# The rows of the weight units lie 4352 bytes apart in memory instead of 4096

## The chip, the cores and the metric

The kernel runs on one Trainium2 chip, as one program on 8 cores. Each core has its own copies of its inputs, and the cores exchange nothing. The time is the device time of the slowest core, in microseconds (us); lower is better. Cores 0 to 3 are one die, cores 4 to 7 the other. Cores are also looked at here in neighbouring pairs: 0 and 1, 2 and 3, and so on.

## The reference: one step of a hybrid decoder layer

One layer is computed for a prompt of 256 tokens and for 8 samples of 8 tokens each, all in float32, with shared weights:

```python
z = rmsnorm(x, g_attn) @ w_in                     # 2048 -> GLA q,k,v,r; FoX q,k,v,f; two gates
o_gla = gla_chunked(gq, gk, gv, log_a, s0)        # 4 heads of gated linear attention
o_fox = fox_prompt(...) or fox_sample(...)        # 8 heads; the samples also read a paged cache
merged = sigmoid(gate_a) * (o_gla @ w_pa) + sigmoid(gate_b) * (o_fox @ w_pb)
x = x + merged @ w_o
h = rmsnorm(x, g_ffn)
y = rmsnorm(x + (silu(h @ w_gate) * (h @ w_up)) @ w_down, g_final)   # 2048 -> 5632 -> 2048
```

Beside y, the keys, values, forget values and GLA states are outputs.

## The kernel before

Each core takes one sample (8 tokens) and 32 of the prompt's 256 tokens, 40 tokens in all, through the whole layer, and reads all weights for it. For the keys and values of the other prompt tokens it works on all 256. Few tokens stand against many weights, so the traffic from memory is what the kernel is built around.

All large weights are cut ahead of time, on the host, into **units** of 128 rows (one for each SBUF partition) by `WIDTH` = 1024 floats: 4096 bytes a row, 512 KB a unit. `_tiles` and `_blocks` do the cutting, `_lay_out` joins the units to the arrays `w_key`, `w_gq`, `w_gla`, `w_fox`, `w_gates`, `w_pa`, `w_pb`, `w_out`, `w_gate_up` and `w_down`. In each array row follows row and unit follows unit without a gap.

`PLAN` is a fixed list of 488 units in the order of their use: first the projections of `w_in` mixed with the attention (units 0 to 175 with `w_pa`), then `w_pb` and `w_out` (to unit 223), then for each of 11 blocks of the feed-forward 16 units of `w_gate_up` and 8 of `w_down`. `source(u)` names the place of unit u in memory. SyncE (SP) issues one DMA a unit, in the order of `PLAN`, into a ring of `RAW` = 16 slots of the SBUF tile `weights_raw`; the DMA of unit u waits until TensorE is done with unit u - 16:

```python
def load(u):
    if u >= RAW:
        sp.wait_ge(on["units_done"], u - RAW + 1)
    sp.dma_start(raw[:, u % RAW, :], source(u)).then_inc(landed[u % RAW], 16)
```

TensorE waits for `landed[u % RAW]` of a unit, does its matmuls (lines 955 and 958, two helpers for all of them) and raises `units_done`. VectorE, ScalarE and GpSimd turn finished sums into the next inputs. SP's queue holds, ahead of the units, four DMAs of `xT` (128 rows of 4224 bytes each, 16896 bytes apart in memory) and one of `w_narrow`. ScalarE's queue carries `rules`, `gains` and `x_tokens`, GpSimd's the cache, the state and most outputs.

Of the kernel before, what the change touches and what calls it, by code (L numbers as in the profile page):

```python
# [14 lines left out]
P = 128  # L15
# [6 lines left out]
GH, DK, DV = 4, 128, 256  # L22
FH, DH = 8, 128
# [17 lines left out]
WIDTH = 1024  # L41
# [13 lines left out]


RAW = 16
HALF = P // 2
PAIR = HALF + MINE
WIDE = BLOCK // 2  # L60


J_GQ, J_FQ, J_R = 0, 1, 3
J_GATE_A = J_R + 2
J_GATE_B = J_GATE_A + NBLOCK
J_PA = J_GATE_B + NBLOCK
J_PB = J_PA + NBLOCK
J_OUT = J_PB + NBLOCK
J_FFN = J_OUT + NBLOCK
# [151 lines left out]
def hybrid_step(nc, xT, x_tokens, page_rows, row_in_page, cache_kT, cache_v, cache_lf, state_gla, g_final, gains_in, rules_in, a2_in, w_narrow,  # L221
                w_key, w_gq, w_gla, w_fox, w_gates, w_pa, w_pb, w_out, w_gate_up, w_down, y_out, kT, v_prompt, v_sample, lfT, state_s, state_p):
    def source(u):
        kind, n, i = PLAN[u]
        if kind == "down":
            return w_down[8 * n + i]
        if kind == "key":
            return w_key[2 * n + i] if n < GH else w_fox[2 * (n - GH) + i]
        if kind == "gv":
            return w_gla[8 * n + i]  # L230
        if kind == "fv":
            return w_fox[2 * FH + 8 * n + i]
        if n < J_FQ:
            return w_gq[i]
        if n < J_R:
            return w_fox[2 * FH + 16 + 8 * (n - J_FQ) + i]
        if n < J_GATE_A:
            return w_gla[16 + 8 * (n - J_R) + i]
        if n < J_PA:
            return w_gates[8 * (n - J_GATE_A) + i]  # L240
        if n < J_PB:
            return w_pa[4 * (n - J_PA) + i]
        if n < J_OUT:
            return w_pb[4 * (n - J_PB) + i]
        if n < J_FFN:
            return w_out[8 * (n - J_OUT) + i]
        return w_gate_up[8 * (n - J_FFN) + i]

    with ExitStack() as ctx:
        def sb(name, shape, dt=F32):  # L250
            return ctx.enter_context(nc.sbuf_tensor(name, shape, dt))
# [3 lines left out]

        raw = sb("weights_raw", [P, RAW, WIDTH])
        x_in = sb("x_in", [P, KT, T])
# [106 lines left out]
        def bank(b, a=0, n=512, rows=P):  # L364
            return psum[0:rows, b, a:a + n]

        def bank3(b, a, m, n, rows=P):
            return psum[0:rows, b, a:a + m * n].rearrange("p (m n) -> p m n", m=m)

        def turned():  # L370

            return bank3(TURN, 0, TILES, HALF)[:, :, 0:MINE]

        def sums_of(b, s, n=MINE):
            return psum[HALF * s:HALF * s + n, b, 0:WIDE]

# [12 lines left out]
        on = {name: ctx.enter_context(nc.semaphore(name)) for name in SIGNALS}  # L389
        landed = [ctx.enter_context(nc.semaphore(f"weights_landed_{s}")) for s in range(RAW)]  # L390

# [3 lines left out]
        def _(sp):  # L395
# [6 lines that stand above are left out]
# [73 lines left out]
        def _(act):  # L475
# [81 lines left out]
            def fox(u, g):  # L557
# [11 lines left out]
                if u == FV_END[g] + 1:  # L569
                    act.wait_ge(on["units_done"], FV_END[g] + 1)  # L570
                    act.activation(moved[0:HALF, :], psum[HALF:P, g, :], ACT.Copy, scale=rstd_tok[HALF:P, 4:5]).then_inc(on["fv_moved"], 1)
                    act.activation(o_fox[:, 2 * g, :], bank(HEADS[g], 0, DH), ACT.Copy)
# [98 lines left out]
        def _(dve):  # L671
            steps = [0]

            def link(instruction):
                steps[0] += 1
                instruction.then_inc(on["vector_steps"], 1)
                dve.wait_ge(on["vector_steps"], steps[0])
# [82 lines left out]
            def gla(u):  # L760
# [17 lines left out]
                for n in range(2):  # L778
                    if u == GV_END[n] + 1:
# [4 lines left out]
                        if n == 0:  # L784
                            link(dve.tensor_copy(state_end[:, :], psum[HALF:P, MORE, 0:DV]))
                            dve.tensor_tensor(state_end[:, :], psum[0:HALF, MORE, 0:DV], state_end[:, :], ALU.add).then_inc(on["gv_read"], 1)
                        else:
# [165 lines left out]
        def _(pe):  # L953
# [26 lines left out]
            def multiply(u):  # L980
                kind, n, i = PLAN[u]
                pe.wait_ge(landed[u % RAW], 16 * (u // RAW + 1))

# [310 lines left out]
    return [w[:, c:c + BLOCK][:, order].reshape(n, 2, P, BLOCK).transpose(0, 2, 1, 3).reshape(n, P, WIDTH) for c in columns]  # L1294


def _by_halves(x):

    out = np.zeros((PAIR, NBLOCK, 2, P), np.float32)
    tiles = x.reshape(-1, NBLOCK, 2, 2, P)  # L1300
    for s in range(2):
        out[HALF * s:HALF * s + MINE] = tiles[:, :, :, s, :]
    return out.reshape(PAIR, NBLOCK, WIDE)
# [47 lines left out]
def _lay_out(inputs):  # L1351
    a = {name: np.asarray(v) for name, v in inputs.items()}
    w_in = a["w_in"][0]
    whole = [BLOCK * m for m in range(NBLOCK)]
    join = np.concatenate
    narrow = np.zeros((D, 32), np.float32)
    narrow[:, 0:RANK] = w_in[:, GA1:GA1 + RANK]
    narrow[:, RANK:RANK + FH] = w_in[:, FF:FF + FH]
    gate, up = (_blocks(a[name][0], [BLOCK * b for b in range(FB)]) for name in ("w_gate", "w_up"))
    down = a["w_down"][0].reshape(FB, 2, 2, P, NBLOCK, TILES, P)[..., SPLIT, :].transpose(0, 4, 1, 3, 2, 5, 6)  # L1360
    shared = {
        "row_in_page": np.arange(P, dtype=np.int32).reshape(P, 1),
        "cache_kT": a["cache_k"][0].transpose(0, 3, 2, 1).reshape(POOL * DH, FH * PAGE),
        "cache_v": a["cache_v"][0].reshape(POOL * PAGE, FH * DH),
        "g_final": _by_halves(np.broadcast_to(a["g_final"], (MINE, D))),
        "cache_lf": a["cache_lf"][0].reshape(POOL * PAGE, FH),
        "w_narrow": narrow.reshape(KT, P, 32).transpose(1, 0, 2),
        "w_fox": join(_tiles(w_in, [FK + DH * h for h in range(FH)]) + _blocks(w_in, [FV, FV + BLOCK], False) + _blocks(w_in, [FQ, FQ + BLOCK])),
        "w_gates": join(_blocks(w_in, [GATE_A + c for c in whole] + [GATE_B + c for c in whole])),
        "w_pb": join(_blocks(a["w_pb"][0], whole)),  # L1370
        "w_out": join(_blocks(a["w_o"][0], whole)),
        "w_gate_up": join([t for pair in zip(gate, up) for t in pair]),
        "w_down": down.reshape(8 * FB, P, WIDTH),
    }
    shared = {n: np.ascontiguousarray(v) for n, v in shared.items()}
    turns = []
    for core in range(CORES):

        heads = [(core // 2 + i) % GH for i in range(GH)]
        wide = np.array([DV * h + c for h in heads for c in range(DV)])  # L1380
        thin = np.array([DK * h + c for h in heads for c in range(DK)])
        if core % 2:
            thin[0:DK] = np.roll(thin[0:DK], ZDK)
        gains = np.zeros((P, G_ALL), np.float32)
        for at, g in ((G_ATTN, a["g_attn"]), (G_FFN, a["g_ffn"]), (G_FINAL, a["g_final"]), (G_GLA, a["g_gla_norm"][0][wide])):
            g = g.reshape(-1, P)
            gains[:, at:at + g.shape[0]] = g.transpose(1, 0)
        gains[32:32 + FH, B_FOX] = a["b_fox_f"].reshape(FH)
        for j in range(4):
            for r in range(RANK):  # L1390
                gains[32 * j + r, G_JOIN + r] = 1.0
            for h in range(FH):
                gains[32 * j + RANK + h, G_JOIN + 32 + h] = 1.0
        turns.append({
            "gains": gains,
            "a2": join([a["w_gla_a2"][0][:, thin], a["b_gla_a"][:, thin]]),
            "w_key": join(_tiles(w_in[:, GK + thin], [DK * h for h in range(GH)])),
            "w_gq": join(_blocks(w_in[:, GQ + thin], [0])),
            "w_gla": turns[-1]["w_gla"] if core % 2 else join(_blocks(w_in[:, GV + wide], [0, BLOCK], False) + _blocks(w_in[:, GR + wide], [0, BLOCK])),
            "w_pa": turns[-1]["w_pa"] if core % 2 else join(_blocks(a["w_pa"][0][wide, :], whole)),  # L1400
        })
        turns[-1] = {n: np.ascontiguousarray(v) for n, v in turns[-1].items()}
    maps, positions = [], []
    for core in range(CORES):
        position, rules = _rules(core)
        positions.append(position)
        x = join([a["x_sample"][core], a["x_prompt"][0][position]])
        heads = [(core // 2 + i) % GH for i in range(GH)]
        state = a["state_gla"][0, core][heads]
        if core % 2:  # L1410
            state[0] = np.roll(state[0], ZDK, axis=0)
        own = {
            "x_tokens": _by_halves(x[0:MINE]),
            "xT": x.reshape(T, KT, P).transpose(2, 1, 0),
            "page_rows": np.repeat(a["page_table"][core:core + 1], P, axis=0),
            "state_gla": state.transpose(1, 0, 2),
            "rules": rules,
        }
        maps.append({**{n: np.ascontiguousarray(v) for n, v in own.items()}, **shared, **turns[core]})
    return maps  # L1420
# [46 lines left out]
```

## Time and profile before

| | |
|---|---|
| time, median of 3 runs | 821.02 us (819.55 to 821.43) |
| the profiled execution's own time | 821.37 us |
| its span (slowest core, core 2) | 819.0 us |
| spans of the 8 cores | 816.9 to 819.0 us |
| moved by DMA on core 2 | 265.14 MB, 324 GB/s over the span |
| busy: TensorE, its weight loads, VectorE, ScalarE, GpSimd | 81%, 41%, 10%, 7%, 2% |

The time is the span and 2.4 us around it. The profile is of one execution and, where no core is named, of core 2. In its strips a digit is a slice of the span, in tenths of busy time. The DMA share is the mean over a core's 16 DMA engines; in short windows it can come out a little over 1, since a packet counts whole where it starts. A packet of a unit is one row of 4096 bytes; packets under 512 bytes on the same queue are the increments of semaphores.

### The profile page before, as it was taken

Reading aid. Unit: us, or ns where it says so; the run is one execution under the profiler, and the core shown is the slowest. Engines: PE = TensorE matmul, PEld = TensorE weight load, DVE = VectorE, ACT = ScalarE, POOL = GpSimd, SP = SyncE. Lnnn points to the kernel's source line nnn. Section 1 sums busy time; section 2 is a strip of 40 time slices with the busy share of each in tenths; the row PEclk is TensorE's granted clock in tenths of the full one; section 3 lists DMA queues with packets and bytes.
Section 4 is the critical chain, followed back from the end, with each engine's and each line's share of the span. In section 5 each row is a group of like instructions: output and inputs, shape, how many; then the busy total and the mean of one; then the engine's idle time right before and its main releaser. Section 6 shows DMA issues by size and latency. Waiting matters only on the chain.

```text
span 819.0 us, 11031 instructions; the slowest of 8 cores (816.9 to 819.0 us)
## 1 busy us (share of the span) xinstructions
PE 667.4 (81%) x4969; PEld 338.1 (41%) x4969; DVE 84.8 (10%) x187; ACT 60.4 (7%) x145; POOL 15.2 (2%) x29
## 2 busy tenths in 40 slices
PE   4999999999999999988878766666666666676665
PEld 3756765576676655532323222222222222222221
DVE  4213121121302200100000000000000000000002
ACT  4131010000100101000100000000000000000001
POOL 2200000000000000000000000000000000000000
PEclk9999999999999998888878999999999999999999
DMA  8999999999999999999999999999999999999994
GB/s 263 330 338 325 337 320 316 302 324 331 338 324 341 324 332 329 333 331 327 336 321 346 317 343 330 335 344 316 345 319 339 322 336 328 338 340 323 336 324 152
DMA packets 73021, 265.14 MB, mean 324 GB/s; under 512 B 8462, under 2 KB 8462, under 8 KB 72847
## 3 DMA queue, kind: packets, MB, share of 16 engines
q1 hardware_dynamic: 71109, 258.52, 95.6%
q0 software_dynamic: 1344, 4.01, 1.4%
q10 hardware_dynamic: 522, 1.91, 0.7%
q8 instruction: 39, 0.64, 0.3%
q14 instruction: 7, 0.06, 0.0%
HBM read 263.06 MB, written 1.34 MB: 323 GB/s over the span
## 4 chain that ended last, share of the span: by engine, by line
DMA 59%; PE 37%; SPq 3%; issue 0%; ACT 0%; DVE 0%; DVEq 0%
PE banks L955 36%; DMA weights_raw<-in_w_gate_up 26%; DMA weights_raw<-in_w_down 25%; DMA weights_raw<-in_w_out 5%; DMA weights_raw<-in_w_fox 3%; SPq L400 3%; PE banks L958 1%; SPq L403 0%; ACT y L644 0%; ACT y L636 0%; SPq L404 0%; DVE resid L907 0%; ACT rms L491 0%; ACT rms L490 0%; DVE rms L915 0%
## 5 line engine op out<-in xcount | busy, mean ns | idle before, releaser
L955 PE MATMUL banks<-weights_raw,area 128*40 128x256 f32 x2368 | 329.1, 404 | 131.9 <-DMA weights_raw<-in_w_gate_up 84.8
L955 PEld LDWEIGHTS banks<-weights_raw,area 128*40 128x40 f32 x2368 | 125.5, 120 | 329.9 <-DMA weights_raw<-in_w_gate_up 168.8
L955 PE MATMUL banks<-weights_raw,x_in 128*40 128x256 f32 (+2 forms) x1024 | 132.5, 432 | 1.2 <-DMA weights_raw<-in_w_fox 1.2
L955 PE MATMUL banks<-x_in,weights_raw 128*128 128x264 f32 x384 | 92.8, 401 | 10.5 <-DMA weights_raw<-in_w_key 10.5
L955 PEld LDWEIGHTS banks<-x_in,weights_raw 128*128 128x128 f32 x384 | 74.4, 197 | 27.6 <-DMA weights_raw<-in_w_key 11.2
L955 PEld LDWEIGHTS banks<-weights_raw,x_in 128*40 128x40 f32 (+2 forms) x1024 | 55.2, 116 | 45.1 <-issue 10.2
L857 DVE SCALAR_TENSOR_TENSOR y<-banks,rms,y 104x256 f32<-104x256 f32 x11 | 5.3, 483 | 385.7 <-PE banks L955 385.7
L955 PE MATMUL banks<-weights_raw,y 128*32 128x128 f32 (+2 forms) x416 | 30.7, 329 | 0.0
L955 PEld LDWEIGHTS banks<-weights_raw,y 128*32 128x32 f32 (+1 forms) x416 | 16.6, 117 | 21.4 <-issue 17.4
L613 ACT ACTIVATE y<-banks,rms 104x256 f32<-104x256 f32 x11 | 5.2, 474 | 213.0 <-PE banks L955 213.0
L955 PE MATMUL banks<-weights_raw,fox_in 128*40 128x256 f32 x128 | 17.6, 438 | 0.0
L955 PE MATMUL banks<-weights_raw,gla_in 128*40 128x256 f32 x128 | 17.5, 413 | 0.0
L627 ACT ACTIVATE area<-banks 128x160 f32<-128x160 f32 x11 | 3.3, 304 | 171.7 <-PE banks L958 171.7
L955 PE MATMUL banks<-probs_t,x_tok 128*128 128x256 f32 x64 | 16.0, 392 | 0.0
L864 DVE RECIPROCAL gates<-exps 104x256 f32<-104x256 f32 x8 | 14.0, 1753 | 0.3
L955 PEld LDWEIGHTS banks<-probs_t,x_tok 128*128 128x128 f32 x64 | 11.5, 189 | 4.5 <-issue 3.2
L955 PE MATMUL banks<-mix,x_tok 128*128 128x192 f32 x64 | 12.5, 339 | 0.0
L955 PEld LDWEIGHTS banks<-weights_raw,fox_in 128*40 128x40 f32 x128 | 8.6, 132 | 7.6 <-issue 0.5
L955 PEld LDWEIGHTS banks<-mix,x_tok 128*128 128x128 f32 x64 | 10.2, 189 | 3.2 <-issue 3.2
L955 PEld LDWEIGHTS banks<-weights_raw,gla_in 128*40 128x40 f32 x128 | 7.4, 123 | 8.0 <-issue 3.3
L599 ACT ACTIVATE exps<-banks,rstd_tok 104x256 f32<-104x256 f32 x8 | 3.8, 474 | 80.7 <-PE banks L955 80.7
L740 DVE TENSOR_TENSOR fox_k<-banks,rstd_x 128x264 f32<-128x264 f32 x8 | 3.5, 432 | 57.5 <-PE banks L955 57.5
(220 smaller groups left out, 216.9 us busy)
## 6 DMA issues: line engine op xcount, KB each, us to landing
weights_raw<-in_w_gate_up SPq DMA_DIRECT2D x176, 512.0 KB, 19.1
weights_raw<-in_w_down SPq DMA_DIRECT2D x88, 512.0 KB, 19.1
weights_raw<-in_w_gates SPq DMA_DIRECT2D x64, 512.0 KB, 13.4
weights_raw<-in_w_fox SPq DMA_DIRECT2D x48, 512.0 KB, 14.9
weights_raw<-in_w_gla SPq DMA_DIRECT2D x32, 512.0 KB, 14.4
weights_raw<-in_w_out SPq DMA_DIRECT2D x32, 512.0 KB, 18.7
weights_raw<-in_w_pa SPq DMA_DIRECT2D x16, 512.0 KB, 11.9
weights_raw<-in_w_pb SPq DMA_DIRECT2D x16, 512.0 KB, 10.1
```

The source lines that it names most:

```text
L400: sp.dma_start(raw[:, u % RAW, :], source(u)).then_inc(landed[u % RAW], 16)
L599: act.activation(exps[0:PAIR, j % 2, :], result, ACT.Exp, scale=rstd_tok[0:PAIR, 5:6]).then_inc(on["block_copied"], 1)
L613: act.activation(silu_g[:, 0, :], result, ACT.Silu, scale=rms[:, 0, 1:2]).then_inc(on["block_copied"], 1)
L627: act.activation(hidden[b % 2][:, :, :], turned(), ACT.Copy).then_inc(on["turned_copied"], 1)
L740: dve.tensor_tensor(out, bank(n if n < 2 else 0, 0, T), rstd_x[:, :], ALU.mult).then_inc(on["key_read"], 1)
L857: dve.scalar_tensor_tensor(out=hidden_tok[:, b % 2, :], in0=result, scalar=rms[:, 0, 1:2], in1=silu_g[:, 0, :], op0=ALU.mult, op1=ALU.mult ...
L864: dve.reciprocal(gates[:, j - J_GATE_A, :], e).then_inc(on["gate_ready"], 1)
L955: return pe.matmul(out, lhsT, rhs, start=start, stop=stop, skip_group_check=True)
L958: return pe.transpose(out, in_, ident[0:rows, 0:rows])
```

## The change

`PITCH` = 1088 floats (4352 bytes, 17 times 256) is new. The host copies each of the ten arrays of units into one whose rows have 1088 floats: 1024 of the weights and 64 zeros. `source` takes the first 1024 of each row, so the same bytes go to the same slots, from addresses 4352 bytes apart. A unit spans 544 KB of memory instead of 512 KB. `w_narrow`, `xT` and all other inputs stay as they are.

```diff
+PITCH = WIDTH + 64
@@ def source(u):
         if kind == "down":
-            return w_down[8 * n + i]
+            return w_down[8 * n + i][:, 0:WIDTH]
...
         if n < J_FFN:
-            return w_out[8 * (n - J_OUT) + i]
-        return w_gate_up[8 * (n - J_FFN) + i]
+            return w_out[8 * (n - J_OUT) + i][:, 0:WIDTH]
+        return w_gate_up[8 * (n - J_FFN) + i][:, 0:WIDTH]
...
+def _apart(name, w):
+
+    if not name.startswith("w_") or name == "w_narrow" or w.shape[2] != WIDTH:
+        return w
+    out = np.zeros((w.shape[0], P, PITCH), np.float32)
+    out[:, :, 0:WIDTH] = w
+    return out
...
-    shared = {n: np.ascontiguousarray(v) for n, v in shared.items()}
+    shared = {n: np.ascontiguousarray(_apart(n, v)) for n, v in shared.items()}
...
-        turns[-1] = {n: np.ascontiguousarray(v) for n, v in turns[-1].items()}
+        turns[-1] = {n: np.ascontiguousarray(_apart(n, v)) for n, v in turns[-1].items()}
```

No instruction is added, removed or moved on any engine; 488 DMA instructions have another address and another step between rows. In the built program the source of a unit's DMA is, in floats, a step of 1024 taken 128 times before and a step of 1088 taken 128 times now, each with a run of 1024.

## Rows read from the trace of the kernel before

**Rows 1.** The page: span, busy time of the engines, its strip of DMA, the weights' queue.

```profile
span 819.0 us, 11031 instructions; the slowest of 8 cores (816.9 to 819.0 us)
PE 667.4 (81%) x4969; PEld 338.1 (41%) x4969; DVE 84.8 (10%) x187; ACT 60.4 (7%) x145; POOL 15.2 (2%) x29
...
DMA  8999999999999999999999999999999999999994
...
q1 hardware_dynamic: 71109, 258.52, 95.6%
```

**Rows 2.** Windows of core 2: busy us and instructions by engine, clock, DMA share, GB/s.

```profile
0.00:50.00 50.00, 37.97 (x212) 24.62 (x212) 14.74 (x31) 16.22 (x25) 11.19 (x21) 0.97 0.95 305
50.00:345.00 295.00, 294.15 (x2349) 183.97 (x2351) 55.44 (x116) 27.08 (x74) 4.07 (x8) 0.97 0.99 327
345.00:800.00 455.00, 325.64 (x2341) 125.73 (x2338) 9.96 (x26) 13.88 (x35) 0.00 (x0) 0.95 1.00 332
```

**Rows 3.** The page: the chain that ended last, by engine and by line.

```profile
DMA 59%; PE 37%; SPq 3%; issue 0%; ACT 0%; DVE 0%; DVEq 0%
PE banks L955 36%; DMA weights_raw<-in_w_gate_up 26%; DMA weights_raw<-in_w_down 25%; DMA weights_raw<-in_w_out 5%; DMA weights_raw<-in_w_fox 3%; SPq L400 3%; PE banks L958 1%; SPq L403 0%; ACT y L644 0%; ACT y L636 0%; SPq L404 0%; DVE res
```

**Rows 4.** Waits, over the span, and SP's own: us in total, times, longest.

```profile
PEld banks L955 <- DMA weights_raw<-in_w_gate_up: 168.8, 171, 2.6
...
PE banks L955 <- DMA weights_raw<-in_w_gate_up: 84.8, 153, 2.1
...
SPq L400 <- PE banks L955: 490.5, 396, 7.1
```

**Rows 5.** DMA from 345 to 800 us: slices of 11.4 us, packets, the weights' queue.

```profile
GB/s 333 330 320 339 342 329 318 337 340 343 296 342 345 345 305 343 340 345 297 336 345 343 304 331 346 340 311 339 337 340 309 336 344 341 321 327 331 342 321 329
DMA packets 41363, 150.86 MB, mean 332 GB/s; under 512 B 4593, under 2 KB 4593, under 8 KB 41342
...
q1 hardware_dynamic: 41342, 150.54, 99.9%
```

**Rows 6.** DMA from 26 to 28 us: packets and the weights' queue, alone at work.

```profile
DMA packets 223, 0.82 MB, mean 408 GB/s; under 512 B 24, under 2 KB 24, under 8 KB 223
...
q1 hardware_dynamic: 223, 0.82, 103.7%
```

**Rows 7.** Core 1, then core 2, then core 3: windows of 10 us.

```profile
460.00:470.00 10.00, 6.63 (x52) 2.43 (x48) 0.00 (x0) 0.47 (x1) 0.00 (x0) 1.00 1.00 320
...
460.00:470.00 10.00, 6.32 (x48) 2.36 (x48) 0.00 (x0) 0.47 (x1) 0.00 (x0) 1.00 0.98 289
480.00:490.00 10.00, 7.51 (x58) 2.97 (x58) 0.48 (x1) 0.30 (x1) 0.00 (x0) 1.00 1.01 349
...
460.00:470.00 10.00, 5.90 (x46) 2.13 (x42) 0.00 (x0) 0.48 (x1) 0.00 (x0) 1.00 0.99 291
480.00:490.00 10.00, 7.67 (x58) 2.92 (x58) 0.48 (x1) 0.30 (x1) 0.00 (x0) 1.00 1.02 347
```

**Rows 8.** The weights' DMAs of two arrays: issue ns min/median/max, then time to landing.

```profile
L400 SPq DMA_DIRECT2D weights_raw<-in_w_pa x16: 327/328/957, 247.2 to 303.1; - x16
...
DMA to landing us min/median/max: 7.7/11.9/18.1
...
L400 SPq DMA_DIRECT2D weights_raw<-in_w_down x88: 447/1386/4492, 424.4 to 793.3; - x88
...
DMA to landing us min/median/max: 17.4/19.1/21.1
```

**Rows 9.** Core 2 from 6 to 10 us, while the rows of xT go through.

```profile
6.00:10.00 4.00, 0.00 (x0) 0.00 (x0) 1.32 (x6) 3.51 (x7) 0.00 (x0) 1.00 0.94 279
```

More of the change, by code:

```diff
@@ L225, in source @@
         if kind == "down":
-            return w_down[8 * n + i]
+            return w_down[8 * n + i][:, 0:WIDTH]
         if kind == "key":
-            return w_key[2 * n + i] if n < GH else w_fox[2 * (n - GH) + i]
+            return w_key[2 * n + i][:, 0:WIDTH] if n < GH else w_fox[2 * (n - GH) + i][:, 0:WIDTH]
         if kind == "gv":
-            return w_gla[8 * n + i]
+            return w_gla[8 * n + i][:, 0:WIDTH]
         if kind == "fv":
-            return w_fox[2 * FH + 8 * n + i]
+            return w_fox[2 * FH + 8 * n + i][:, 0:WIDTH]
         if n < J_FQ:
-            return w_gq[i]
+            return w_gq[i][:, 0:WIDTH]
         if n < J_R:
-            return w_fox[2 * FH + 16 + 8 * (n - J_FQ) + i]
+            return w_fox[2 * FH + 16 + 8 * (n - J_FQ) + i][:, 0:WIDTH]
         if n < J_GATE_A:
-            return w_gla[16 + 8 * (n - J_R) + i]
+            return w_gla[16 + 8 * (n - J_R) + i][:, 0:WIDTH]
         if n < J_PA:
-            return w_gates[8 * (n - J_GATE_A) + i]
+            return w_gates[8 * (n - J_GATE_A) + i][:, 0:WIDTH]
         if n < J_PB:
-            return w_pa[4 * (n - J_PA) + i]
+            return w_pa[4 * (n - J_PA) + i][:, 0:WIDTH]
         if n < J_OUT:
-            return w_pb[4 * (n - J_PB) + i]
+            return w_pb[4 * (n - J_PB) + i][:, 0:WIDTH]
         if n < J_FFN:
-            return w_out[8 * (n - J_OUT) + i]
-        return w_gate_up[8 * (n - J_FFN) + i]
+            return w_out[8 * (n - J_OUT) + i][:, 0:WIDTH]
+        return w_gate_up[8 * (n - J_FFN) + i][:, 0:WIDTH]
     with ExitStack() as ctx:
```

## The prediction, made before the changed kernel ran

> **What bounds the kernel now.** I read the strips first. The DMA strip stands at 9 from the second slice to the last but one, while TensorE is busy 667.4 of 819.0 us and no other engine over 85 [rows 1]. The windows by stage say where each limit lies. From 345 to 800 us the 16 DMA engines have a share of 1.00 at 332 GB/s, and TensorE is busy only 325.64 of 455 us: this stage is set by the transfers alone. From 50 to 345 us TensorE is busy 294.15 of 295 us, and the DMA share is still 0.99, at 327 GB/s: two limits side by side [rows 2]. The chain that ended last gives 59% to DMA and 36% to line 955, the same two parts [rows 3]. TensorE waits for `w_gate_up` 84.8 us in total and its weight loads 168.8 us, and SP in turn waits 490.5 us for TensorE before it may refill a slot [rows 4]. SP's wait is not a cause: a unit of `w_down` needs 19.1 us from issue to landing [rows 8] and one is moved every 0.524 MB / 332 GB/s = 1.58 us, so about 12 units are queued at the DMA engines at any time. They never run dry. In the feed-forward a nanosecond more or less for each packet goes straight into the time.
>
> What is such a packet's time made of? From 345 to 800 us the weights' queue carries 41,342 packets, of which 4,593 are semaphores [rows 5]; the other 36,749 are rows. 455 us x 16 engines / 36,749 = 198 ns a row of 4096 bytes. From 26 to 28 us, with that queue alone, the same kind of row goes at 408 GB/s [rows 6], 4096 x 16 / 408 = 161 ns. So an engine can take a row in 161 ns, and 37 ns of the 198 are waiting for something behind the engines. The pairs tell what it is like: at 460 us cores 2 and 3 fall to 289 and 291 GB/s together while core 1 has 320, and at 480 us they have 349 and 347 [rows 7]. Two cores that share nothing in the program rise and fall together: the limit is one that a pair has in common, on the memory's side. That is what a new layout could touch, and nothing else here could be.
>
> **The change part by part.** *Instructions.* No engine gets another instruction or another order. SP's DMA keeps its two levels, 128 steps and a run of 1024 floats. Its issue takes 0.33 us where it waits for nothing, against 1.58 us a unit [rows 8]; even twice that would be hidden by the queue of 12 units. Cost: 0. *Packets and bytes.* A row is a packet of its own already (36,749 rows in 150.54 MB is 4096 bytes each [rows 5]), though the source lies in one piece, so the gap cuts nothing apart. The 256 bytes between rows are not read. Cost: 0. *TensorE and the rest.* They see the same bytes in the same slots. Cost: 0.
>
> *Addresses.* This is the only term left: the time of a packet goes from 198 ns to 198 + d. The trace of before has no weight unit in another layout, so d is bounded from both sides. Downwards, the fastest row that it shows is the 161 ns above, which would turn 455 us into 150.86 MB / 408 GB/s = 370 us, a gain of 85 us in that stage. Upwards, the nearest row with gaps between its rows is `xT`, 4224 bytes at steps of 16,896: from 6 to 10 us it goes at 279 GB/s with a share of 0.94 [rows 9], that is 297 GB/s when busy. With 150.86 MB after 345 us and 305 x 50 + 327 x 295 = 111.7 MB before it, that rate would give 508 + 376 us instead of 455 + 345: 84 us more. Both ends are far from the middle and weak: the 161 ns come from 2 us just behind a slower stretch, and `xT` is read in the first microseconds, beside the small packets of the start.
>
> Between the ends I take d = 0, for one reason in the rows: in the 40 slices of the feed-forward the rate doesn't depend on what is read. They hold `w_out`, `w_gate_up` and `w_down` by turns, at addresses all over 150 MB. Leave out the dips, which come every fourth slice whatever array is being read (296, 305, 297, 304, 311, 309), and most others lie at 336 to 346 [rows 5]. If the way in which 16 engines' rows fall on the memory mattered much, arrays that begin elsewhere and mix differently should show it. It looks like a limit on bytes, and the bytes stay.
>
> A rule bears on this. The Trainium skill, "DMA: Bandwidth & Descriptors", section "Latency and other measured facts", tells of copies whose rows lay large powers of two apart and lost half their rate; 4 KiB more a row restored it and 192 bytes more did not, and it advises tiles that lie contiguously where no such pad is used. By that rule these units are already in the good layout and a pad of 256 bytes is of the kind that did nothing: 821 us. No run here shows such a pitch.
>
> The sum: 821.4 us of the profiled execution (span 819.0 and 2.4 around it), plus 0 for each part. It stands 0.35 us above the median of 821.02, so I forecast **821 us**, and 817 to 825 for this case.
>
> **The rivals.** *The streams spread and the packets get faster.* Each of the 16 engines reads runs of rows that begin 16 KB apart now and 17 KB then, so engines in step no longer meet the memory at the same phase. For it: 37 ns of 198 are waiting, and 408 GB/s has been seen. Against it: the flat slices. Price: if every slice came up to the best ones, 345 GB/s, the feed-forward takes 150.86 / 345 = 437 us, 18 less. The part before would take 111.7 / 345 = 324 us, 21 less, but there TensorE is busy 294.15 of 295 us, and the gain can only be banked in the ring: at `w_pa` a unit lands in 11.9 us, so some 8 units are in flight and the other 8 slots hold landed ones [rows 8]. Filling these is worth at most 8 x 1.58 = 13 us. So 790 to 803; I take **797 us**. The Trainium skill's "HBM Reference", section "Specifications", puts a core's share of the memory at about 358 GB/s; with it the feed-forward would take 421 us, 34 less. This trace's feed-forward at 332 lies below that figure.
>
> *The rows straddle and the packets get slower* (the other side). Before, each row fills one aligned block of 4096 bytes if its array starts on one; at 4352 bytes nearly every row covers parts of two, and a unit spreads over 6% more memory. If the memory opens something for each block that it touches, it does so more often. For it: `xT`, the one input with gaps, is the slowest stream of large packets that I could find. Against it: the mixture in that window. It decides from the first nanosecond, since no slack lies between a packet and the end: 1.6 us of 819 is 0.4 ns of 198. Price: up to 84 us; as `xT`'s window is mostly start-up I take a third, 28 us: **849 us**.
>
> *The transfers get faster and TensorE takes over.* This caps the first rival and isn't one by itself: in the feed-forward TensorE needs 325.64 us [rows 2], so a gain there is not cut off before 455 - 326 = 129 us, while the projections are cut at once.
>
> *The change doesn't do what it says*: more and smaller packets, or the pad read too. The packets' size speaks against it, as above; a pad that is read would be 6% more bytes, 0.0625 x 800 = 50 us. I give it 1 in 100, within the slower case.
>
> **How the numbers follow.** No effect 0.38, faster packets 0.31, slower packets 0.31. I can't put the two rivals apart: the one has headroom on its side, the other the only row with gaps. A difference of 0.2%, 1.6 us, is about what a measurement of this kernel tells from none. Of the first case's 0.38 I leave 0.30 within it and 0.04 on either side, since so direct a sensitivity turns small effects into measurable ones. That gives faster 0.35, same 0.30, slower 0.35. For the range: below 792 and above 851 I leave some 0.09 each, the far parts of the rivals' bounds; the likeliest case's own range stands above.
>
> **What would show it.** In the changed profile the packets of the weights' queue should again be 71,109 in the whole span, with 258.52 MB [rows 1]; any other number refutes the packets' part. The windows from 345 us on should have a DMA share of 1.00 and 332 GB/s: 345 would be the first rival, 320 or less the second. A dip every fourth slice should stay, and the pair's cores should still move together. If the rate rises, TensorE's waits for `w_gate_up` shrink from 84.8 us, and in the projections units land later after issue, or SP waits longer, since the ring fills. If the rate is the same and the time isn't, the argument itself is wrong, and the end must be set by something that I have taken as hidden. My forecast fails if the memory's waiting depends on the phase between the 16 engines' rows, which arrays at other addresses but with the same 4096-byte steps would never have shown me: the flat slices all have that step in common.

## The result and the profile after

The changed kernel takes 824.73 us in the median of 17 runs against 821.16 us for the kernel before in 17 runs beside it. The ratio is 1.0039, with a 95% interval of 1.0027 to 1.0051: slower by 0.3 to 0.5%. The forecast was 821 us, no change. In some executions of either kernel, and in most of those beside e9 to e12, one pair of cores or more takes some 3 to 7% longer; the ratios and means here leave such executions out, and for e9 to e12 such pairs.

The page of the changed kernel, on its slowest core, 5:

```profile
span 822.7 us, 11031 instructions; the slowest of 8 cores (817.1 to 822.7 us)
...
DMA packets 73021, 265.14 MB, mean 322 GB/s; under 512 B 8462, under 2 KB 8462, under 8 KB 72847
...
q1 hardware_dynamic: 71109, 258.52, 95.8%
```

Packets and bytes of the weights' queue are those of [rows 1] to the last one. What can have changed is the time that they took. The windows of the same core (busy us and count by engine, clock, DMA share, GB/s):

```profile
50.00:345.00 295.00, 288.14 (x2359) 179.84 (x2361) 56.31 (x118) 27.08 (x74) 4.06 (x8) 1.00 1.00 326
345.00:800.00 455.00, 312.90 (x2312) 120.56 (x2308) 9.12 (x24) 13.90 (x35) 0.00 (x0) 0.98 1.01 332
```

Against [rows 2] the rates are 326 for 327 and 332 for 332 GB/s. A change of 0.4% is 1.3 GB/s, hardly more than the rounding of these rows, so they can't carry it; the end of the chain can. These are its last links, in the kernel before and in the changed one (start us, us, what):

```profile
793.34 17.38 DMA weights_raw<-in_w_down
810.77 1.09 PE banks L955 x8
```

```profile
796.60 17.69 DMA weights_raw<-in_w_down
814.34 1.09 PE banks L956 x8
```

The matmuls on the last unit begin 3.57 us later, and the span is 3.7 us longer: nearly all of the loss lies ahead of the last landing, and the 8.2 and 8.4 us behind it are alike. TensorE's waits are a little longer than in [rows 4]:

```profile
PE banks L956 <- DMA weights_raw<-in_w_gate_up: 90.4, 171, 2.8
...
SPq L401 <- PE banks L956: 472.1, 392, 5.4
```

These waits prove nothing by themselves: TensorE's granted clock on this core is 1.00 and 0.98 in the two stages, against 0.97 and 0.95 in [rows 2], and a TensorE that is done with a unit sooner waits longer for the next.

The 40 slices from 345 to 800 us look at first as if the layout had changed their shape. The first line is the core above, 5; the second is core 6 of the same execution:

```profile
GB/s 338 339 332 328 332 335 331 327 331 339 337 313 334 340 334 327 331 341 328 327 330 335 337 325 326 337 342 321 328 330 342 329 327 336 332 331 332 329 333 336
```

```profile
GB/s 340 318 338 336 333 317 343 334 331 309 338 336 343 310 344 337 342 305 338 338 341 308 340 338 332 313 346 343 330 314 344 339 327 314 345 337 328 316 342 341
```

In [rows 5], core 2 of the kernel before, dips to 296, 305, 297 and 304 stood every fourth slice. On core 5 of the changed kernel they are shallow, on core 6 they are as regular as before, down to 305. The kernel before has both kinds too. Its core 7 is this:

```profile
GB/s 338 325 339 324 337 326 346 324 338 323 337 331 332 333 326 337 341 327 327 326 341 336 322 334 340 334 326 323 342 337 321 328 342 335 328 319 345 330 331 319
```

How deep the dips are differs far more from pair to pair than between the two kernels. Over the last 36 of these slices the standard deviation is 6.7 to 14.6 GB/s on the eight cores before and 5.4 to 12.4 after, about the same for the two cores of a pair. A slice-by-slice view of one core therefore says nothing here on what the layout does.

A sign that does bear on it is in the spans of the cores, which a single page doesn't show:

```profile
core 0: 821.4 us, clock 0.970
core 1: 817.3 us, clock 0.989
...
core 5: 822.7 us, clock 0.983
```

Cores 0 and 1 are a pair and end 4.1 us apart. In the one execution kept of the kernel before, all eight lie between 816.9 and 819.0. The spans of all executions make it a number, in e1 and e5 below.

### The profile page after: what moved, and what is told of

The parts are those of the page before. It is cut to its first block, busy times and chain, and to the rows that moved or that the text cites. A ratio compares the mean times of both kernels' runs of the same rounds, so it can differ in the third digit from the quotient of the medians.

```text
span 822.7 us, 11031 instructions; the slowest of 8 cores (817.1 to 822.7 us)
## 1 busy us (share of the span) xinstructions
PE 649.4 (79%) x4969; PEld 328.8 (40%) x4969; DVE 84.8 (10%) x187; ACT 60.5 (7%) x145; POOL 15.2 (2%) x29
## 3 DMA queue, kind: packets, MB, share of 16 engines
q1 hardware_dynamic: 71109, 258.52, 95.8%
## 4 chain that ended last, share of the span: by engine, by line
DMA 63%; PE 33%; SPq 3%; issue 0%; ACT 0%; DVE 0%; DVEq 0%
DMA weights_raw<-in_w_gate_up 37%; PE banks L956 32%; DMA weights_raw<-in_w_down 14%; DMA weights_raw<-in_w_out 7%; DMA weights_raw<-in_w_fox 3%; SPq L401 3%; DMA weights_raw<-in_w_pb 2%; PE banks L959 1%; SPq L404 0%; ACT y L645 0%; ACT y L637 0%; SPq L405 0%; DVE resid L908 0%; ACT rms L491 0%; ACT rms L492 0%
## 5 line engine op out<-in xcount | busy, mean ns | idle before, releaser
L956 PE MATMUL banks<-weights_raw,area 128*40 128x256 f32 x2368 | 320.1, 393 | 147.1 <-DMA weights_raw<-in_w_gate_up 90.4
L956 PEld LDWEIGHTS banks<-weights_raw,area 128*40 128x40 f32 x2368 | 121.8, 117 | 340.0 <-DMA weights_raw<-in_w_gate_up 173.7
L956 PE MATMUL banks<-weights_raw,x_in 128*40 128x256 f32 (+2 forms) x1024 | 129.6, 422 | 3.6 <-DMA weights_raw<-in_w_gq 1.8
L956 PE MATMUL banks<-x_in,weights_raw 128*128 128x264 f32 x384 | 90.8, 394 | 9.8 <-DMA weights_raw<-in_w_key 9.8
L956 PEld LDWEIGHTS banks<-weights_raw,fox_in 128*40 128x40 f32 x128 | 6.8, 116 | 13.1 <-DMA weights_raw<-in_w_pb 9.5
```

Of the source, the lines that this page charges most:

```text
L956: return pe.matmul(out, lhsT, rhs, start=start, stop=stop, skip_group_check=True)
```

## The experiments

Ratios are to the kernel before on the same chip, with their 95% intervals. "Mean of the cores" is the mean span over eight cores and all executions of a kernel, "apart in a pair" how far its two cores end from each other. What is said below of aligned blocks takes for granted that the arrays themselves begin at round addresses; no view shows where they begin.

**e1, the kernel before once more**, no edit.

> The kernel before once more, unchanged, for the spans of its eight cores in five executions. In the one profile of before they lie 2.1 us apart (816.9 to 819.0) with a mean of 817.9; in the fifteen undisturbed executions of the changed kernel 3.6 to 10.8 us apart, with a mean of 819.6 and a slowest core at 822.7. Theory 'slower packets' (the memory gives a pair fewer bytes each us when rows have gaps): the mean of the cores here is near 817.5, lower than 819.6 by most of the 3.3 us, and the spread is a matter of chance, 4 to 8 us here too. Theory 'uneven pairs' (a pair gets as many bytes as before, only its two cores share them less evenly): the mean here is near 819.6 and the spread 2 to 3 us.

Ratio 0.9996 (0.9987 to 1.0004). The mean of the cores is 820.6 us on this chip, the slowest 822.2, the cores of a pair 1.5 us apart; the runs of before beside it say 820.7, 822.7 and 1.6. Neither number is comparable with the 819.6 of the changed kernel, whose runs had a kernel before of 821.16 us beside them and not of 824.5: from one chip to another the mean of the same kernel moved from 816.1 to 820.8 us, more than the whole effect. My 817.5 was wrong for that reason. What stands is that pairs end 1.5 us apart here and 2.9 in the changed kernel.

**e2, where rows begin**: arrays 256 bytes further on, no gaps (each array is one flat run of floats here).

```diff
+PITCH = WIDTH + 0
+UNIT = P * PITCH + 0
+SHIFT = 64
...
+    def unit(w, n):
+        at = SHIFT + n * UNIT
+        return w[at:at + P * PITCH].rearrange("(p w) -> p w", p=P)[:, 0:WIDTH]
```

> Rows and units follow each other without a gap, as before, but each array of units begins 256 bytes further on, so every row straddles two aligned blocks of 4096 bytes. Theory 'straddling rows': as slow as the changed kernel, ratio 1.003 to 1.005. Theory 'gaps between rows' (more memory spanned for the same bytes): ratio 1.000, within 0.001. Theory 'phase between the engines' rows': ratio 1.000 too, as the 16 engines' rows keep their distance of 16 KB.

1.0023 (1.0012 to 1.0034): about half of the loss, without any gap. The mean of the cores rose by 1.3 us, the slowest by 2.1.

**e3, a gap as long as a row**: `PITCH = WIDTH + 1024`, no shift.

> The rows lie 8192 bytes apart: a gap as long as a row, so no row straddles an aligned block of 4096 bytes, and a unit spans 1 MB. Theory 'straddling rows': ratio 1.000. Theory 'gaps between rows': slower, and by more than the 0.4% of a 6% gap; if the cost went with the memory spanned it would be some 16 times that, 1.06. Theory 'phase': a change of either sign of up to some per cent, as the engines' rows come to lie 32 KB apart, all steps a power of two.

1.0259 (1.0241 to 1.0276), and its windows say where (core 2; below it the same core of e1):

```profile
100.00:200.00 100.00, 95.62 (x744) 58.32 (x742) 20.87 (x47) 8.91 (x23) 1.28 (x2) 1.00 0.99 305
200.00:300.00 100.00, 89.47 (x618) 58.10 (x618) 19.45 (x34) 7.64 (x22) 1.19 (x3) 1.00 0.99 298
345.00:800.00 455.00, 321.37 (x2338) 127.75 (x2335) 12.46 (x32) 12.73 (x35) 0.00 (x0) 0.96 1.00 330
```

```profile
100.00:200.00 100.00, 100.00 (x760) 62.93 (x758) 20.75 (x45) 9.13 (x24) 1.58 (x3) 1.00 0.98 322
...
345.00:800.00 455.00, 311.37 (x2322) 120.60 (x2322) 9.11 (x24) 13.85 (x35) 0.00 (x0) 0.99 1.00 331
```

Nearly all of the loss is in the first stage, at about 300 GB/s; the feed-forward has 330 for 331. No row straddles a block of 4096 bytes here, so "straddling rows" can't be all, and a price per gap can't be either, since 296 of the 488 units pay nearly nothing.

**e4, unit steps**: rows without gaps, 32 KB free behind each unit (`PITCH = WIDTH + 0`, `UNIT = P * PITCH + 8192`, `SHIFT = 0`).

> Rows without gaps inside a unit, but each unit begins 544 KB after the one before, as in the changed kernel, with the gap in one piece behind the unit's last row. Rows stay aligned to 4096 bytes. Theory 'straddling rows': ratio 1.000. Theory 'gaps between rows': 1.000, since within a unit nothing is spread. Theory 'where a unit lies among its neighbours decides' (the steps between the units in flight): 1.003 to 1.005, as the changed kernel has.

0.9996 (0.9987 to 1.0006). Where a unit lies among its neighbours costs nothing, and neither does the flat form of the arrays that e2, e3, e12 and e13 share with it.

**e5, the changed kernel beside before on one chip**, no further edit.

> The changed kernel once more, beside the kernel before on one and the same chip, for the spans of the eight cores of both. On the chip of the first four runs the kernel before had a mean of its cores of 820.7 us and its two cores of a pair ended 1.6 us apart. Theory 'slower packets': ratio 1.003 to 1.005 and the mean over the cores rises by as much as the slowest core, some 3 us. Theory 'uneven pairs': the slowest core rises by 3 us and the mean by less than 1, the cores of a pair end 3 us apart instead of 1.6.

1.0049 (1.0035 to 1.0063). The mean of the cores rises from 816.1 to 818.5 us, the slowest core from 817.9 to 821.9, and the cores of a pair end 3.5 us apart instead of 1.6. Neither theory alone: 2.4 of the 4.0 us (2.0 to 2.8 by a 95% interval) are packets that took longer on all cores, the other 1.6 come from pairs that end less evenly, and the time is that of the slowest core.

**e6 and e7, the change in one stage alone.**

```diff
+APART = ("w_out", "w_gate_up", "w_down")      # e6; e7 has the other seven arrays
-    if not name.startswith("w_") or name == "w_narrow" or w.shape[2] != WIDTH:
+    if name not in APART or w.shape[2] != WIDTH:
```

> The 4352-byte rows for w_out, w_gate_up and w_down alone (296 of 488 units), 4096 for the rest. Theory 'straddling rows' and every other in which each packet costs the same more: 0.6 of the whole, ratio 1.0025. Theory 'only the first stage suffers' (with rows 8192 bytes apart the rate fell from 327 to some 307 GB/s between 50 and 345 us and stayed at 330 after it): 1.000.

> The 4352-byte rows for the arrays of the first stage alone (w_key, w_gq, w_gla, w_fox, w_gates, w_pa, w_pb: 192 of 488 units), 4096 for w_out, w_gate_up and w_down. Each packet costs the same more: ratio 1.0015. Only the first stage suffers: 1.003 to 1.005, all of it.

e6: 1.0023 (1.0013 to 1.0032), e7: 1.0012 (1.0003 to 1.0022), both as "each packet the same more" has it (1.0025 and 1.0015). Together 0.35%, beside 0.39 and 0.49 for the whole change. The 345 to 800 us of the two on one chip: e6 on its core 2, then e6 on its core 0, then e7 on its core 3:

```profile
GB/s 324 335 338 335 329 339 330 334 325 344 330 330 332 341 326 337 325 338 329 329 332 334 334 327 333 337 334 332 328 331 345 328 325 338 338 332 325 341 329 336
DMA packets 41504, 151.37 MB, mean 333 GB/s; under 512 B 4609, under 2 KB 4609, under 8 KB 41483
```

```profile
GB/s 341 341 343 305 345 341 340 295 341 340 345 306 338 342 339 308 346 339 342 312 339 341 328 318 340 340 331 326 324 343 337 324 332 338 340 319 334 334 333 313
```

```profile
GB/s 325 342 349 317 320 342 347 324 320 344 344 322 313 345 348 327 310 353 339 324 326 344 345 320 320 346 341 323 330 344 336 321 324 341 347 315 324 346 344 321
DMA packets 41521, 151.45 MB, mean 333 GB/s; under 512 B 4611, under 2 KB 4611, under 8 KB 41499
```

e7, whose feed-forward rows are the old ones, swings between 310 and 353. e6 is smooth on core 2 and swings between 295 and 346 on core 0, with the same 256 bytes between its rows. So the pitch doesn't remove the swing. What it does is small: both means are 333, and e6 has the slower feed-forward by a hair. From 345 to 700 us the eight cores moved 118.06 MB each in the mean, e7's 118.31, 0.2% more.

**e8, e15 and e14, other pitches everywhere**: `PITCH = WIDTH + 256`, `+ 128` and `+ 512`, so 5120, 4608 and 6144 bytes.

> Rows 5120 bytes apart everywhere: a gap of 1024 bytes, four times that of the change; three rows in four straddle an aligned block of 4096 bytes (15 in 16 do at 4352), and a unit spans 640 KB, 25% more. Theory 'straddling rows': ratio 1.002, no more than with 256 bytes. Theory 'gaps between rows': between the 1.004 of 4352 and the 1.026 of 8192 bytes, about 1.009 if it goes with the gap.

> Rows 4608 bytes apart everywhere: twice the gap of the change, beginning at multiples of 512. Theory 'a block of 512 bytes is cut' (256 bytes off the even places): 1.002, what is left of 1.0045 without the cut. Theory 'the distance decides, the more the longer the gap': between the 1.004 of 4352 and the 1.010 of 5120, about 1.006.

> Rows 6144 bytes apart everywhere, beginning at multiples of 2048. Theory 'where rows begin decides': 1.000, as the shift by 2048 cost nothing. Theory 'the distance decides, the more the longer the gap': above the 1.010 of 5120, about 1.015. Theory 'the distance decides by its remainder, powers of two being worst': anything between 1.000 and 1.02.

5120: 1.0104 (1.0088 to 1.0119). 4608: 1.0116 (1.0096 to 1.0136). 6144: 1.0015 (1.0005 to 1.0025). With the 1.0039 of 4352 and the 1.0259 of 8192 this is no line that rises with the gap, and 6144 refutes every theory by which a longer gap costs more. e15 has the cores of a pair 3.8 us apart, e14 1.8. The core of e15 that ended last, 6:

```profile
50.00:345.00 295.00, 289.38 (x2349) 179.94 (x2345) 56.78 (x118) 27.16 (x74) 4.08 (x8) 0.99 0.99 324
345.00:800.00 455.00, 312.37 (x2292) 122.45 (x2294) 9.48 (x25) 12.59 (x34) 0.00 (x0) 0.97 1.00 328
```

At 4608 bytes the feed-forward pays too, with 328 GB/s on this core and 328 to 330 on all eight, where e13, no slower than before and on the same chip, has 330 or 331 on each. Where 8192 hurt nearly the first stage only, this pitch hurts both. It is also the one pitch of the five at which the dips are gone on all eight cores: over the same 36 slices the standard deviation is 4.4 to 5.3 GB/s.

**e9, e10 and e11, long gaps in one stage**: `APART` as in e7 with 8192 bytes (e9) and 12288 bytes (e11), and as in e6 with 8192 bytes (e10).

> Rows 8192 bytes apart in the arrays of the first stage alone. Everywhere at once this pitch cost 2.6%, and its trace showed the loss between 50 and 345 us (some 307 GB/s for 327) and next to nothing after it. Theory 'the first stage's arrays suffer': ratio 1.022 to 1.026. Theory 'the stage suffers for another reason than its own gaps' (traffic behind it): 1.00 to 1.01.

> Rows 8192 bytes apart in w_out, w_gate_up and w_down alone. Theory 'the first stage's arrays suffer': 1.002 to 1.004. Theory 'each packet with a gap behind it costs more, the more the longer the gap': 0.6 of 1.026, so 1.016.

> Rows 12288 bytes apart in the first stage's arrays alone: a gap of two rows, 4096-byte alignment kept, and a step that is no power of two. Theory 'gaps between rows': slower than with 8192 bytes in the same arrays. Theory 'phase' (engines whose rows lie a power of two apart meet the memory at one place): back to within 0.3% of before.

The kernel before beside them: 827.8 us in the mean of its pairs, with a standard error of 0.3. e9: 845.7, 2.2% more (the ratio is 1.0266, 1.0217 to 1.0315, from three executions beside four). e10: 829.2 with a standard error of 0.3, 0.2% more. e11: 828.8 with a standard error of 0.5, 0.1% more, which may be nothing. So the first stage suffers from 8192 bytes in its own arrays and from no gap as such: with twice the gap the loss is gone. That speaks for "phase", the only theory left of those that I named, but it is argued and not shown. A plain phase of powers of two should have hurt the feed-forward as well, and 8192 spares it. Whether that lies in the arrays or in what else goes on in the first stage was not tried.

**e12 and e13, other beginnings**: `SHIFT = 512` and `SHIFT = 256`, 2048 and 1024 bytes, no gaps.

> No gaps, each array of units begins 2048 bytes further on instead of 256. Every row straddles a 4096-byte block as with 256, half and half. Theory 'straddling rows': ratio 1.0023 again, within 0.001. Theory 'a finer block decides' (one of 512, 1024 or 2048 bytes, which a shift by 2048 doesn't cut): ratio 1.000.

> No gaps, each array of units begins 1024 bytes further on. Theory 'a block of 2048 or 4096 bytes is cut': 1.002, as the shift by 256. Theory 'a block of 512 or 1024 bytes is cut': 1.000, within 0.001, since a shift by 1024 cuts neither. Then the 1.0% of the 5120-byte pitch, whose rows begin at multiples of 1024, can't come from where rows begin and must come from the distance between them.

e12: 827.1 us against 827.8, no loss (the 0.15% by which the mean of the cores rose in e2 would be 1.3 us). e13: 1.0006 (0.9996 to 1.0015), no loss that shows. Only the shift by 256 bytes cost something. "Straddling rows" falls in the form that I gave it, since the rows straddle blocks of 4096 bytes in all three; if a block is cut, it is one of 512 or 1024 bytes. And the 1.0% of 5120 bytes, whose rows begin at multiples of 1024 as e13's do, must come from the distance.

**e16, longer rows**: from `w_out` on, two neighbouring units side by side as rows of 8192 bytes, one DMA of 1 MB for both; the last two units stay single.

```diff
+                if wide(u):
+                    if u % 2 == 0:
+                        sp.wait_ge(on["units_done"], u + 1 - RAW + 1)
+                        sp.dma_start(raw[:, u % RAW:u % RAW + 2, :].rearrange("p a w -> p (a w)"), both(u)).then_inc(landed[u % RAW], 16)
+                    return
                 sp.dma_start(raw[:, u % RAW, :], source(u)).then_inc(landed[u % RAW], 16)
...
+    return w.reshape(-1, 2, P, WIDTH).transpose(0, 2, 1, 3).reshape(-1, P, 2 * WIDTH)
```

> From w_out on (296 units) two neighbouring units lie side by side, as rows of 8192 bytes without gaps, and come as one DMA of 1 MB; the last two units stay single. Theory 'longer contiguous pieces for each engine are cheaper' (gaps cost, so the opposite gains): ratio 0.99 to 0.997, from w_out on 334 GB/s or more instead of 332. Theory 'the pair's limit is on bytes': 1.000, or up to 1.002 from the coarser steps of the ring.

0.9893 (0.9874 to 0.9912): 815.35 us beside 824.65. This beats both kernels. Its page and its windows (core 6):

```profile
q1 hardware_dynamic: 49941, 258.51, 94.8%
```

```profile
50.00:345.00 295.00, 289.71 (x2365) 181.56 (x2365) 56.29 (x118) 27.42 (x75) 4.07 (x8) 0.99 1.00 327
345.00:800.00 455.00, 287.22 (x2340) 134.85 (x2338) 9.12 (x24) 13.85 (x35) 0.00 (x0) 0.99 0.99 337
```

337 GB/s where 332 stood in [rows 2] and 330 or 331 in e13 on the same chip, and in that stage alone.

**e17, the large DMA without the long rows**: e16 with the units as before in memory and a source of two runs of 4096 bytes a partition.

> From w_out on one DMA brings two units, 1 MB, as in the faster kernel, but the units lie in memory as in the kernel before: rows of 4096 bytes. Theory 'the length of the contiguous rows gains': ratio 1.000, or up to 1.002 from the coarser steps of the ring. Theory 'fewer, larger DMAs gain' (half the semaphore increments): 0.989, as the rows of 8192 bytes had.

1.0010 (0.9999 to 1.0021). Its 345 to 800 us (core 0):

```profile
GB/s 344 334 338 319 340 329 343 314 329 333 340 330 333 314 341 339 316 313 348 330 333 311 339 340 340 300 345 335 339 312 327 341 336 330 318 339 340 319 324 340
DMA packets 38988, 150.54 MB, mean 331 GB/s; under 512 B 2293, under 2 KB 2293, under 8 KB 38968
```

Half the semaphore increments (2,293 for 4,593) and no gain. So e16 gained by its rows and not by its larger DMAs. A row is one packet, so from `w_out` on e16 has longer contiguous rows and also half as many packets (over the span 49,941 in the queue for 71,109, increments included). Which of the two counts isn't told apart.

**e18, long rows with the gap of the change**: e16 with 256 bytes behind each row of 8192 (`[:, 0:2 * WIDTH]` of rows of `2 * WIDTH + 64`).

> The rows of 8192 bytes from w_out on, now with 256 bytes between them (a step of 8448); the first stage as before. Theory 'a loss for each row with a gap': half of the 0.0023 that 256 bytes cost in these arrays with rows of 4096, on top of 0.9893: 0.990 to 0.991. Theory 'the distance decides, as it did between 4608, 5120, 6144 and 8192': any ratio from 0.989 to 1.000.

0.9870 (0.9852 to 0.9888), 814.01 us beside 825.27, the fastest of all. The windows of core 4:

```profile
345.00:800.00 455.00, 303.10 (x2373) 139.47 (x2370) 10.80 (x28) 14.39 (x37) 0.00 (x0) 0.95 0.99 338
```

The same 256 bytes that cost 0.23% in these arrays with rows of 4096 cost nothing with rows of 8192. It isn't a price for each row with a gap. e16 and e18 ran on different chips and their intervals touch, so that the gap even gains there isn't shown.

## Why the prediction was wrong, point by point

**What bounds the kernel** was right: the DMA share of the changed kernel's two stages is 1.00 and 1.01, and where the rate changed clearly the time followed, down in e3 and up in e16.

**Instructions, packets, bytes, TensorE: 0 each** was right for packets and bytes, by the page after; that SP's issues and TensorE cost nothing fits them, but no run took these two alone.

**Addresses: d = 0** is the step that failed. By e5 the mean of the cores rose by 2.4 of 816 us, so d is 0.6 ns of 198, and by the slowest core, 4.0 us, 1 ns. The place was named rightly, the memory that a pair shares; the size 0 was not. My reason for it was that the rate in the slices doesn't depend on the array that is read. That is so, but all those arrays had the same step between rows, as I wrote at the end of the prediction. Such slices couldn't show an effect of another step, of either sign. It was a term put at nothing from rows that don't bear on it. That 824.73 still lies within the 817 to 825 given for no effect is owed to the width of that range and to the smallness of d, and isn't a step that came right.

**The signs** came as I had listed them for no effect: 71,109 packets, 332 GB/s from 345 us on, a dip every fourth slice (on core 6 as deep as 305), the cores of a pair alike. All of them are too coarse for a change of 0.4%. The same rate with another time was to mean that something hidden sets the end, and that doesn't follow either: the 2.4 us of e5 are 1 GB/s of 328, less than the windows can tell. The spans of the cores over many executions were not on my list, and they are what shows it.

The Trainium skill's rule in "DMA: Bandwidth & Descriptors", section "Latency and other measured facts" (tiles that lie contiguously, or a pad of 4 KiB where the pitch is a large power of two; 192 bytes did not help there), agrees with the runs here in its first part: no pitch tried with rows of 4096 beat contiguous ones. My step from it, that 256 bytes more would do nothing to rows that lie contiguously, did not hold: they cost 0.4%. And 4 KiB more from a step of 4096, e3, was the worst of all at 2.6%. The page's figures are for rows of 16 KiB with steps from 512 KiB up, so these runs don't contradict them; they show that the pad doesn't carry over to short contiguous rows.

**The rival "straddling"** had the right sign, and perhaps half of the result: a shift of 256 bytes alone costs 0.23% (e2). Its price of 28 us was seven times the 4.0 us of e5, as `xT`'s window was no measure of a layout. The mechanism that I gave it, blocks of 4096 bytes, falls with e12 and e13.

**The rival "the streams spread"** was wrong in sign at this pitch. That the distance between rows acts is shown by 4608, 5120, 6144 and 8192 bytes; that some distance would gain with rows of 4096 was not found. That the engines' rows lie 16 KB apart and then 17 was my account; no view here shows which engine takes which rows. The upper end, 345 GB/s over a stage, was reached by none; rows twice as long gave 338. The Trainium skill ("HBM Reference", section "Specifications") puts a core's share at about 358 GB/s; the stages of all runs here lie below it, and only the 2 us of [rows 6] above.

**The slowest core** was missing from the sum. The sum starts from the slowest core and adds to it what an average packet costs, as if all cores moved together. With this pitch the cores of a pair end 3.5 us apart instead of 1.6, which made 1.6 of the 4.0 us of e5.

What stays open: by what mechanism a gap of 256 bytes slows a row, as no run shows it; how much of the loss at 4352 bytes is where rows begin (e2 suggests half) and how much the distance, as the two can't be set apart at a gap of 256; which bits of an address decide, since 4608 costs 1.2%, 6144 0.15% and 8192 2.6%; why the first stage alone suffers from 8192; and what makes the dips deep on one pair and shallow on the next.

## What to carry to other kernels

Where the DMA share is 1.00, the layout in memory is a knob of its own, and it is tried, not argued: six pitches cost from 0.1 to 2.6%, in no order, and none gained with rows of 4096 bytes. Longer contiguous rows for each partition are the first thing to try: they gave 1.1 to 1.3%, and larger DMAs with short rows gave nothing. Averages over a stage hide effects of 0.4%; the spans of all cores over several executions, beside the kernel before on the same chip, show them. A pattern that is seen on one core is looked for on the other seven, before and after, before it is called an effect: here the dips looked cured on the core that the page happened to show.

## What the runs showed of the hardware that I had not expected

- The rate of 16 engines reading rows of 4096 bytes swings with a period of about 45 us, without gaps and with 256 bytes between the rows: between 310 and 353 GB/s (e7), between 295 and 346 (e6, core 0). Its depth differs from pair to pair; with rows 4608 bytes apart it is gone on all eight (e15).
- Rows 8192 bytes apart run at about 300 GB/s in one stage and its arrays and at 330 in the other stage of the same kernel (e3); 12288 bytes apart they cost the first stage's arrays 0.1%, within the noise (e11).
- Rows of 8192 bytes run at 337 to 338 GB/s from 345 to 800 us where rows of 4096 run at 330 to 333, all eight cores at work (e16 and e18; e13, e17 and e7).
- The same kernel's mean over the cores differs by 0.6% between chips (816.1 and 820.8 us), more than the effect of this change. Beside e9 to e12 it was 827.8 and beside e13 to e16, recorded under the same chip number, 820.6; whether that was one chip at two times isn't known.
- The two cores of a pair end 1.6 us apart with contiguous rows, 3.5 with rows 4352 bytes apart (e5) and 3.8 with 4608 (e15).
